# Head norms in an RWKV-7 and attention block: sums of squares of four column blocks as one group on four column tiles, inverse norms spread in pairs on row tiles

## The chip, the cores and the metric

The kernel runs on the 8 cores of one Trainium2 chip. Each core computes 64 of the 512 positions of the output. The time is the device time of one execution in microseconds, set by the slowest core. Engines are TensorE (PE; its weight loads are PEld), VectorE (DVE), ScalarE (ACT), GpSimd (POOL) and SyncE (SP), which issues most DMAs.

## The reference, cut to what matters

One layer of a streaming encoder: RMS norm, one combined input projection, sliding-window attention and RWKV-7 time mixing side by side, gated sum, output projection, feed-forward part. The change touches the norms of the RWKV keys, one for each head of 64 channels and each position:

```python
kk = heads(k * k_k)                                     # 16 heads of 64
kk = kk / jnp.maximum(jnp.sqrt(jnp.sum(kk * kk, axis=-1, keepdims=True)), 1e-12)
...
s_kk = einsum('bhij,bhj->bhi', S, -kk_t)
S = S * w_t + s_kk * (kk_t * a_t) + v_t * k_t
```

## The kernel before, in words

Channels lie on partitions and the 512 positions on the free axis. The 1024 key channels are 8 column blocks m = 0 to 7 of 128 channels, two heads in each. The stage around the change is a loop over m on every engine, each engine with its own written-out order, tied by semaphores.

- TensorE: for block m two low-rank products (decay into bank 1, learning rate into bank 2, on 64 rows of the array each, L578 and L580), then the k slab of 24 matmuls of 128x512 (L471, slab 1 + 2m, into bank 0), then the v slab of 24 (slab 2 + 2m, into bank 3). They are called slabs k0 to k7 and v0 to v7 here. A slab's weights are split into a high half (`whi`, ScalarE, L875) and a low half (`wlo`, VectorE, L1196), and the raw weights come by DMA on SyncE's queue (L277), where the four ring panels of the q projection are issued too, in block 3's turn.
- ScalarE: scales the k slab into `kS`, makes the exponentials of the summed decay, squares `kS * k_k` into `sq` (L951), moves the v slab out, and makes the tanh of the low-rank products. After block 3's and block 7's part it turns sums into inverse norms with Ln and Exp (L961, L963).
- VectorE: the shift of `kS` (L1247), `kp`, `be`, `bk` (L1259, L1261), `atl` (L1263), the low halves, the scan of the decay, and the multiplication of `atl` and `bk` by the inverse norms (`normed`, L1240 and L1241, counted by semaphore `bt`). `normed(m - 5)` runs at the end of block m's part for m from 5, `normed(3)` to `normed(5)` after the loop, `normed(6)` and `normed(7)` behind the first two score blocks' masks.
- `head_squares(m)` on TensorE (L561) adds block m's two sums over 64 channels into rows 2(m mod 4) and the next of bank 4, in an accumulation over four blocks, with one matmul of an 8-column 0/1 matrix `pick`. It stands in block m + 1 ahead of the k slab, the last one after the loop.
- `spread_norms(m)` on TensorE (L571) spreads a block's two inverse norms over 128 partitions, into bank 7 (even m) or 5 (odd m), with an 8-row 0/1 matrix `selT`. It stands between k and v slab of blocks 5, 6 and 7 (m = 0, 1, 2), after the loop (3), after the first q job (4, 5), and after the first and second score block (6, 7).
- After the loop TensorE makes the attention k and v (L600, L603), the first q job (L508) and eight score blocks (L631) with four transposes each (L639). VectorE masks each score block (L1296, L1297) and from the fifth on transposes into `Tt` (L1289). A triangular solve and the state recurrence (L811, L822, L1434) follow, then the gated sum and the feed-forward part, whose `panel` weights come by DMA.

GpSimd builds `pick` and `selT` at the start and then waits for the scaled x before it makes `hown` (L401).

Of the kernel before, what the change touches and what calls it, by code (L numbers as in the profile page):

```python
# [20 lines left out]
ACT = mybir.ActivationFunctionType  # L21
# [4 lines left out]
T = 512  # L26
D = 1024
KC = D // P
CH = 64
# [40 lines left out]
def build(nc, xT, w_in, cols, sinks, onehot, rel_bias, wdec, waaa, wgate, w_br, w_out, w_up, w_down, out):  # L70
    sems = {}

    def S(name):
        if name not in sems:
            sems[name] = nc.alloc_semaphore(name)
        return sems[name]

    def after(engine, name, value):

        if value > 0:  # L80
            engine.wait_ge(S(name), value)
# [3 lines left out]
    def at_kib(name, shape, kib, dt=F32):  # L85
        return nc.alloc_sbuf_tensor_at(name, [P] + shape, dt, offset=base + int(kib * 1024))
# [21 lines left out]
    atl = at_kib("atl", [KC, T], 102)  # L108
    vb = at_kib("vb", [KC, CH + T], 118)
    tmp = {n: at_kib("t_" + n, [T], 136 + 2 * i) for i, n in enumerate(  # L110
        ["kS", "tw", "cum", "", "eWi", "ta", "kp", "be", "sq"]) if n}
    inv8 = at_kib("inv8", [T], 154)
    eW1 = at_kib("eW1", [NCH, CH + 1], 156)
    pick = at_kib("pick", [4, 8], 207.25)
    selT = at_kib("selT", [4, 2, CH], 190)
    sqt, sqs, rst0 = at_kib("sqt", [KC, T], 102), at_kib("sqs", [T], 136), at_kib("rst0", [T], 188)
    masks0 = at_kib("masks0", [4, P], 148)
    beta = at_kib("beta", [BETA], 152)
# [55 lines left out]
    f = at_kib("f", [KF, CH], 34)  # L174
# [11 lines left out]
    def bank(b, n=1):  # L186
        return PS[:, T * b:T * (b + n)]
# [6 lines left out]
    def col(name, m):  # L194
        c = COL[name] if name in COL else name
        return par[:, c + m:c + m + 1]
# [143 lines left out]
    def _(pool):  # L340
        ms = nc.gpsimd.memset
# [9 lines left out]
        def keep(view, base_, pattern, mult, op=ALU.is_ge, fill=0.0):  # L351

            sel(out=view, in_=view, compare_op=op, fill=fill, base=base_, pattern=pattern,
                channel_multiplier=mult).then_inc(S("set"), 1)
            nm[0] += 1
            pool.wait_ge(S("set"), nm[0])
# [27 lines left out]
        for dst, src in ((fold, ident[:]), (m_strict, mstr), (m_incl, minc), (m_16, m16)):  # L384
            TT(dst[:], src[:, 0:CH], src[:, CH:P], ALU.add).then_inc(S("consts"), 1)

        ms(selT[0:8], 0.0).then_inc(S("set"), 1)
        nm[0] += 1
        pool.wait_ge(S("set"), nm[0])
        keep(selT[0:8], 0, [[-2, 4], [-1, 2], [0, CH]], 1, ALU.not_equal, 1.0)  # L390
        ms(pick[:], 0.0).then_inc(S("set"), 1)
        nm[0] += 1
        pool.wait_ge(S("set"), nm[0])
        sel_f = pick[:].rearrange("p a b -> p (a b)")
        ms(sel_f[0:64, 0:32:10], 1.0).then_inc(S("consts"), 1)
        ms(sel_f[64:128, 1:32:10], 1.0).then_inc(S("consts"), 1)
        pool.wait_ge(S("consts"), 7)

        ms(vb[:, :, 0:CH], 0.0)
# [66 lines left out]
    def _(pe):  # L466
        mm, tr = nc.tensor.matmul, nc.tensor.transpose
# [83 lines left out]
                slab_kc(1, 0, kc - 2)  # L551


        def head_squares(m):

            pe.wait_ge(S("sq"), m + 1)
            if m == 0:
                pe.wait_ge(S("consts"), 7)
            if m == 4:
                pe.wait_ge(S("ss"), 1)  # L560
            mm(bank(4)[0:8, :], pick[:, m % 4, :], tmp["sq"][:], start=(m % 4 == 0), stop=(m % 4 == 3)).then_inc(S("ss_mm"), 1)  # L561

        def spread_norms(m):

            g, i = m // 4, m % 2
            pe.wait_ge(S("inv"), 2 * g + 2)
            if m >= 2:
                pe.wait_ge(S("bt"), m - 1)
            if m == 0:
                pe.wait_ge(S("lora"), 2)  # L570
            mm(bank(7 - 2 * i), selT[0:8, m % 4].rearrange("p a b -> p (a b)"), inv8[0:8, :], start=True,  # L571
               stop=True).then_inc(S("inv_mm"), 1)

        for m in range(KC):
            pe.wait_ge(S("lora"), 3)
            pe.wait_ge(S("wl_in"), 32)
            after(pe, "tw", m)
            mm(bank(1), wl[0:64, P * m:P * m + P], tl[0:64, :], start=True, stop=True).then_inc(S("w_mm"), 1)  # L578
            after(pe, "ta", m)
            mm(bank(2), wl[64:128, P * m:P * m + P], tl[64:128, :], start=True, stop=True).then_inc(S("a_mm"), 1)  # L580
            if m > 0:

                head_squares(m - 1)
                pe.wait_ge(S("k_sh"), m)
                slab_mm(1 + 2 * m, 0)
            if m >= 5:
                spread_norms(m - 5)
            after(pe, "v_sc", m)
            after(pe, "v_sh", m)
            slab_mm(2 + 2 * m, 3)  # L590
        head_squares(KC - 1)
        spread_norms(3)


        pe.wait_ge(S("kvw_in"), 16 * 5)
# [2 lines left out]
        for g in range(2):  # L598
            for kc in range(KC):
                r = mm(bank(0)[:, P * g:P * g + P], kvw[:, kc, P * g:P * g + P], hown[:, kc, :], start=(kc == 0),  # L600
                       stop=(kc == KC - 1))
        for kc in range(KC):
            r = mm(bank(0)[:, 2 * P:3 * P], hown[:, kc, :], kvw[:, kc, 2 * P:], start=(kc == 0), stop=(kc == KC - 1))  # L603
# [1 line left out]

        run(Q_J, last=False)
        spread_norms(4)
        spread_norms(5)


        for i, (hh, C) in enumerate(head_half):
            if i >= 2:
                pe.wait_ge(S("sc_ev"), 2 * (i - 1))
            elif i == 0:
                pe.wait_ge(S("bt"), 4)
                pe.wait_ge(S("kv_ev"), 2)
                pe.wait_ge(S("tw"), KC)
            else:
                pe.wait_ge(S("ta"), KC)
                pe.wait_ge(S("v_sh"), KC)  # L620
            if i == 4:
                pe.wait_ge(S("bt"), KC)
            ps = bank(2 * (i % 2), 2)

            for oo in range(2):
                for mm_ in range(4):
                    for e in range(2):
                        o = (e + oo) % 2
                        m = 4 * hh + mm_
                        c0 = P * (4 * e + mm_)  # L630
                        r = mm(ps[64 * o:64 * o + 64, c0:c0 + P],  # L631
                               atl[64 * e:64 * e + 64, m, P * C + CH * o:P * C + CH * o + CH],
                               bk[64 * e:64 * e + 64, m, 2 * C + o, :], start=True, stop=True)
            r.then_inc(S("sc_mm"), 1)
            after(pe, "at_ev", i)
            if i == 0:
                pe.wait_ge(S("ss"), 2)
            for mm_ in range(4):
                r = tr(bank(4)[:, P * mm_:P * mm_ + P], atl[:, 4 * hh + mm_, P * C:P * C + P], ident[:])  # L639
            r.then_inc(S("atok_mm"), 1)  # L640
            if i < 2:
                spread_norms(6 + i)

        def piece(i):

# [38 lines left out]
        for mm_ in range(4):  # L684
            for hh in range(2):
                m = 4 * hh + mm_
# [43 lines left out]
        for u, (pair, k, s) in enumerate(units):  # L730
# [14 lines left out]
            else:  # L745
# [4 lines left out]
                for hh in range(2):  # L750
# [3 lines left out]
                    for x in range(32):  # L754
                        h, n, i = 8 * hh + x // 4, x // 2 % 2, x % 2
                        o, half = (i + s) % 2, (n + i) % 2
                        rows, cols_ = slice(64 * o, 64 * o + 64), slice(64 * half, 64 * half + 64)
# [108 lines left out]
    def _(act):  # L866
# [54 lines left out]
        def k_scaled(m):  # L921
            act.wait_ge(S("slab_mm"), 2 * m + 2)
            after(act, "at_k", m)
            A(tmp["kS"][:], bank(0), ACT.Copy, scale=col(OM_K, m)).then_inc(S("k_sc"), 1)
            w_hi(3 + 2 * m)

# [8 lines left out]
        for m in range(KC):  # L935
            if m == 0:

                act.wait_ge(S("rms0_mm"), 1)
                low_rank(0)
                k_scaled(0)  # L940
            act.wait_ge(S("cum"), m + 1)
            after(act, "bk_k", m)
            A(tmp["eWi"][:], tmp["cum"][:], ACT.Exp, scale=-1.0).then_inc(S("eWi"), 1)
            after(act, "at_k", m)
            after(act, "eW", m)
            A(eW1[:, :, 1:], tmp["cum"][:].rearrange("p (c t) -> p c t", c=NCH), ACT.Exp).then_inc(S("eW1"), 1)
            act.wait_ge(S("k_sh"), m + 1)
            after(act, "ss_mm", m)
            if m == 0:
                act.wait_ge(S("beta_out"), 16)  # L950
            A(tmp["sq"][:], tmp["kS"][:], ACT.Square, scale=col("k_k", m)).then_inc(S("sq"), 1)  # L951
            act.wait_ge(S("slab_mm"), 2 * m + 3)
            A(vb[:, m, CH:], bank(3), ACT.Copy, scale=col(OM_V, m)).then_inc(S("v_sc"), 1)
            w_hi(4 + 2 * m)
            if m + 1 < KC:
                low_rank(m + 1)
                k_scaled(m + 1)
            if m % 4 == 3:

                act.wait_ge(S("ss"), m // 4 + 1)  # L960
                A(inv8[0:8, :], inv8[0:8, :], ACT.Ln).then_inc(S("inv"), 1)  # L961
                act.wait_ge(S("inv"), 2 * (m // 4) + 1)
                A(inv8[0:8, :], inv8[0:8, :], ACT.Exp, scale=-0.5).then_inc(S("inv"), 1)  # L963

        act.wait_ge(S("kv_mm"), 1)
        A(flat(kd), bank(0)[:, 0:2 * P], ACT.Copy).then_inc(S("kv_ev"), 1)
# [197 lines left out]
    def _(dve):  # L1164
# [78 lines left out]
        for m in range(KC):  # L1243
# [26 lines left out]
            if 4 + 2 * m < NSLAB:  # L1270
                w_low(4 + 2 * m)
            if m % 4 == 3:
                dve.wait_ge(S("ss_mm"), m + 1)
                after(dve, "inv_mm", m - 3)
                TS(inv8[0:8, :], bank(4)[0:8, :], 1e-24, None, ALU.max).then_inc(S("ss"), 1)
            if m >= 5:
                normed(m - 5)
        for m in range(3, 6):
# [314 lines left out]
```

## Time and profile before

| what | value |
|---|---|
| median of 3 runs | 511.81 us (508.9 to 518.78) |
| profiled execution, its own time | 510.89 us |
| its span, slowest core (core 0) | 509.1 us |
| spans of the 8 cores | 500.3 to 509.1 us |
| TensorE busy | 442.2 us, 87% of the span |
| VectorE, ScalarE, GpSimd busy | 234.1, 157.6, 52.6 us |
| mean granted TensorE clock, core 0 | 0.927 |

A granted clock of 1.00 is 2.4 GHz, one of 0.50 is 1.2 GHz. Busy shares are means over stages with different limits, so the stage of the head norms is read by itself.

### The profile page before, as it was taken

The numbers are of one execution on the slowest core, as the hardware profiler recorded it, in microseconds if no ns is written. First come the engines' busy times: TensorE is split into PE (matmuls) and PEld (weight loads), VectorE is DVE, ScalarE is ACT, GpSimd is POOL, SyncE is SP. The second block draws the span as 40 slices with busy tenths as digits, with TensorE's granted clock in tenths as the row PEclk, the third lists the DMA queues.
The fourth block names the chain that finished last, engine by engine and source line by source line (L and its number), as shares of the span: only waits on it lengthen the run. The fifth ranks groups of instructions, "written<-read, shape, count | busy, mean of one in ns | idle before, by whom it ended". The sixth has DMA issues, their size and how long they took to land.

```text
span 509.1 us, 9950 instructions; the slowest of 8 cores (500.3 to 509.1 us)
## 1 busy us (share of the span) xinstructions
PE 442.2 (87%) x4374; PEld 294.7 (58%) x4374; DVE 234.1 (46%) x357; ACT 157.6 (31%) x260; POOL 52.6 (10%) x91
## 2 busy tenths in 40 slices
PE   0399999999999988929999999999987968999774
PEld 0175777666675853518777767899975433444121
DVE  3768666566764899983422221144444141010003
ACT  3626444643351210370141111266630021120001
POOL 7011111010110000480000000002100000000000
PEclk9999999989999998966999986789995896999999
DMA  8836564333006139851364324580009999999970
GB/s 204 171 66 140 135 181 129 78 84 81 2 1 161 53 69 271 244 169 34 97 183 133 114 86 126 150 286 3 1 14 319 300 335 299 322 321 322 319 274 25
DMA packets 61242, 80.19 MB, mean 158 GB/s; under 512 B 7632, under 2 KB 29552, under 8 KB 61200
## 3 DMA queue, kind: packets, MB, share of 16 engines
q1 hardware_dynamic: 58272, 77.31, 51.1%
q10 hardware_dynamic: 2928, 2.26, 2.7%
q8 instruction: 34, 0.56, 0.5%
q14 instruction: 8, 0.07, 0.0%
HBM read 78.22 MB, written 1.05 MB: 156 GB/s over the span
## 4 chain that ended last, share of the span: by engine, by line
PE 70%; DVE 15%; DMA 8%; ACT 3%; issue 3%; ACTq 0%; SPq 0%; DVEq 0%
PE PS L508 17%; PE PS L471 17%; PE PS L671 8%; DMA panel<-w_down 6%; PE PS L523 4%; PE PS L811 3%; PE PS L822 2%; PE PS L631 2%; DVE stmp L1313 2%; PE PS L758 2%; DMA xs<-xT 2%; DVE Tt L1289 2%; DVE XX L1332 2%; PE PS L798 2%; PE PS L571 2%
## 5 line engine op out<-in xcount | busy, mean ns | idle before, releaser
L471 PE MATMUL PS<-r1h,whi 128*128 128x512 f32 x136 | 56.5, 416 | 7.8 <-DVE r1l L1186 6.1
L882 ACT ACTIVATE ytmp<-PS 128x512 f32<-128x512 f32 (+2 forms) x25 | 14.6, 584 | 131.7 <-PE PS L508 123.3
L471 PE MATMUL PS<-r1l,whi 128*128 128x512 f32 x136 | 55.0, 404 | 0.0
L471 PE MATMUL PS<-r1h,wlo 128*128 128x512 f32 x136 | 54.6, 402 | 0.0
L508 PE MATMUL PS<-ring,hown 128*64 128x128 f32 (+3 forms) x252 | 48.4, 421 | 4.2 <-DMA ring<-w_in 4.2
L471 PEld LDWEIGHTS PS<-r1h,whi 128*128 128x128 f32 x136 | 26.6, 195 | 23.9 <-issue 17.6
L508 PE MATMUL PS<-panel,f 128*64 128x512 f32 x128 | 29.9, 600 | 8.0 <-DMA panel<-w_down 7.9
L508 PE MATMUL PS<-panel,hf 128*64 128x512 f32 x128 | 32.0, 649 | 1.7 <-issue 1.7
L508 PEld LDWEIGHTS PS<-ring,hown 128*64 128x64 f32 (+1 forms) x252 | 17.9, 140 | 22.3 <-issue 19.0
L523 PEld LDWEIGHTS PS<-fold,ytmp 128*128 128x128 f32 x176 | 23.5, 210 | 11.8 <-issue 9.7
L471 PEld LDWEIGHTS PS<-r1h,wlo 128*128 128x128 f32 x136 | 26.7, 196 | 5.9
L471 PEld LDWEIGHTS PS<-r1l,whi 128*128 128x128 f32 x136 | 26.8, 197 | 5.1
L523 PE MATMUL PS<-fold,ytmp 128*128 128x64 f32 x176 | 26.3, 300 | 0.7 <-ACT ytmp L882 0.7
L671 PE MATMUL PS<-XX,Asc 64*64 64x64 f32 (+1 forms) x512 | 17.2, 225 | 9.3 <-DVE lg L1343 9.2
L508 PEld LDWEIGHTS PS<-panel,f 128*64 128x64 f32 x128 | 8.4, 136 | 27.1 <-issue 13.2
L1487 DVE TENSOR_REDUCE ssq<-sqo 128x64 f32<-128x256 f32 x6 | 3.4, 588 | 43.8 <-ACT sqo L1160 35.5
L671 PEld LDWEIGHTS PS<-XX,Asc 64*64 64x64 f32 (+1 forms) x512 | 15.1, 138 | 13.8 <-issue 13.3
L1523 DVE TENSOR_TENSOR f<-rl 128x512 f32<-128x512 f32 x4 | 2.8, 693 | 41.8 <-ACT rl L1153 41.8
L1196 DVE TENSOR_TENSOR wlo<-raw,whi 128x1024 fp32r<-128x1024 f32 x17 | 20.7, 1218 | 0.2 <-ACT whi L875 0.2
L508 PEld LDWEIGHTS PS<-panel,hf 128*64 128x64 f32 x128 | 9.5, 148 | 18.6 <-issue 18.2
L1434 DVE TENSOR_TENSOR S<-PS,SV 64x512 f32<-64x512 f32 x14 | 9.5, 679 | 21.8 <-PE PS L822 21.8
L671 PEld LDWEIGHTS PS<-Q,XX 64*64 64x64 f32 (+1 forms) x512 | 14.6, 130 | 7.2 <-issue 7.1
(235 smaller groups left out, 764.6 us busy)
## 6 DMA issues: line engine op xcount, KB each, us to landing
ring<-w_in SPq DMA_DIRECT2D x32, 512.0 KB, 5.6
panel<-w_up SPq DMA_DIRECT2D x16, 1024.0 KB, 18.9
panel<-w_down SPq DMA_DIRECT2D x16, 1024.0 KB, 17.0
raw<-w_in SPq DMA_DIRECT2D x17, 512.0 KB, 4.8
ring<-w_br SPq DMA_DIRECT2D x8, 512.0 KB, 4.0
panel<-w_br SPq DMA_DIRECT2D x4, 1024.0 KB, 8.6
panel<-w_out SPq DMA_DIRECT2D x4, 1024.0 KB, 14.0
xs<-xT SPq DMA_DIRECT2D x4, 512.0 KB, 8.7
```

The source lines that it names most:

```text
L471: r = mm(bank(bank_), w[:, n % 2, kc, :], x[:, kc, :], start=(kc == 0 and k == 0), stop=(kc == KC - 1 and k == 2))
L508: r = mm(acc[rows, cs], lhs(kc), buf[:, i, cs], start=(kc < step), stop=(kc >= kcs - step and q1 == 4))
L523: r = mm(bank(1 if j in LATE_HALF else 5)[0:m, c0:c0 + CH], ytmp[j % 2][0:k, i:i + m], rhs, start=True, stop=True)
L571: mm(bank(7 - 2 * i), selT[0:8, m % 4].rearrange("p a b -> p (a b)"), inv8[0:8, :], start=True, stop=True).then_inc(S("inv_mm"), 1)
L631: r = mm(ps[64 * o:64 * o + 64, c0:c0 + P], atl[64 * e:64 * e + 64, m, P * C + CH * o:P * C + CH * o + CH], bk[64 * e:64 * e + 64, m, 2 * ...
L671: r = mm(bank(2 * s + hh)[out_, n * i:n * i + n], lhsT, rhs, start=True, stop=True)
L758: r = mm(bank(2 * i, 2)[cols_, CH * h:CH * h + CH], RA[2 * pair + i][rows, h, cols_], XT[rows, 2 * pair + i, h, :], start=True, stop=True)
L798: r = tr(bank(2 + 3 * hh)[:, P * mm_:P * mm_ + P], vb[:, 4 * hh + mm_, CH * c:CH * c + P], ident[:])
L811: r = mm(bank(3 + hh)[0:64, CH * i:CH * i + CH], UL[c // 2][c % 2][:, h, :], SV[c % 2][:, h, :], start=True, stop=True)
L822: r = mm(bank(3 + hh)[0:64, CH * i:CH * i + CH], BK[c % 2][:, h, :], UV[c % 2][:, h, :], start=True, stop=True)
L882: A(ytmp[j % 2][0:k, 0:ncol], bank(6 + j % 2)[0:k, 0:ncol], ACT.Copy).then_inc(S("job_ev"), 1)
L1196: TT(wlo[:, n % 2], raw[:, n % 2], whi[:, n % 2].bitcast(F32), SUB).then_inc(S("w_lo"), 1)
```

## The change

`head_squares` is issued for four blocks together: block m's squares stay in a buffer of their own (`sq[0]` to `sq[3]`), and four matmuls with the same 32-column `pick` (only columns 0 and 1 hold ones) write partitions 32j to 32j + 31 of bank 4, j = m mod 4. There is no accumulation any more. The groups stand in block 4 ahead of the k slab and after the loop. VectorE's maximum and ScalarE's Ln and Exp then work on all 128 partitions instead of 8. `spread_norms` is issued for two blocks together: two matmuls with 32 rows of `selT` each, from partitions 32j on, into banks 7 and 5. The pairs are (0, 1) in block 5, (2, 3) in block 7, (4, 5) after the first q job, (6, 7) after the first score block, and a pair waits for both banks to be free. On ScalarE the square no longer waits for the block before to be summed. GpSimd builds `selT` with four selects of 128x128 instead of one of 8x512.

```diff
-    selT = at_kib("selT", [4, 2, CH], 190)
+    sq = [at_kib(f"sq{j}", [T], k) for j, k in enumerate((152, 142, 198, 200))]
+    pick = at_kib("pick", [32], 207.25)
+    selT = at_kib("selT", [2, CH], 190)
...
-        keep(selT[0:8], 0, [[-2, 4], [-1, 2], [0, CH]], 1, ALU.not_equal, 1.0)
+        for j in range(4):
+            keep(selT[:], -32 * j, [[-1, 2], [0, CH]], 1, ALU.not_equal, 1.0)
...
-        def head_squares(m):
+        def head_squares(g):
-            pe.wait_ge(S("sq"), m + 1)
+            pe.wait_ge(S("sq"), 4 * g + 4)
...
-            mm(bank(4)[0:8, :], pick[:, m % 4, :], tmp["sq"][:], start=(m % 4 == 0), stop=(m % 4 == 3)).then_inc(S("ss_mm"), 1)
+            for j in range(4):
+                r = mm(bank(4)[32 * j:32 * j + 32, :], pick[:], sq[j][:], start=True, stop=True)
+            r.then_inc(S("ss_mm"), 1)
...
-        def spread_norms(m):
+        def spread_norms(m0):
+            pe.wait_ge(S("inv"), 2 * (m0 // 4) + 2)
+            after(pe, "bt", m0)
+            for i in range(2):
+                rows = slice(32 * (m0 % 4 + i), 32 * (m0 % 4 + i) + 32)
+                mm(bank(7 - 2 * i), selT[rows].rearrange("p a b -> p (a b)"), inv8[rows, :], start=True,
+                   stop=True).then_inc(S("inv_mm"), 1)
...
-                head_squares(m - 1)
+                if m == 4:
+                    head_squares(0)
...
-            if m >= 5:
+            if m in (5, 7):
                 spread_norms(m - 5)
...
-        head_squares(KC - 1)
-        spread_norms(3)
+        head_squares(1)
...
         spread_norms(4)
-        spread_norms(5)
...
-            if i < 2:
-                spread_norms(6 + i)
+            if i == 0:
+                spread_norms(6)
...
+            after(act, "sq", m)
             A(tmp["kS"][:], bank(0), ACT.Copy, scale=col(OM_K, m)).then_inc(S("k_sc"), 1)
...
-            after(act, "ss_mm", m)
+            after(act, "ss_mm", m // 4)
...
-                A(inv8[0:8, :], inv8[0:8, :], ACT.Ln).then_inc(S("inv"), 1)
+                A(inv8[:], inv8[:], ACT.Ln).then_inc(S("inv"), 1)
...
-                dve.wait_ge(S("ss_mm"), m + 1)
+                dve.wait_ge(S("ss_mm"), m // 4 + 1)
```

## Rows read from the trace of the kernel before

**Rows 1.** Spans by core, with the mean granted clock.
```profile
core 0: 509.1 us, clock 0.927
core 1: 500.3 us, clock 0.945
```

**Rows 2.** Chain of waits, core 0, 40 to 185 us: start, us, what.
```profile
49.03 11.13 PE PS L471 x48
...
61.22 0.95 PE PS L561 x2
...
88.50 5.68 PE PS L471 x24
...
111.00 1.05 PE PS L571 x2
...
132.15 0.62 PE PS L578
...
157.73 1.91 PE PS L571 x4
```

**Rows 3.** Timeline of TensorE ahead of slabs k1 and k5: start, duration, operation, [idle before].
```profile
47.53 1.02 PE L561 MATMUL PS<-t_sq,pick 128*8 128x512 f32 x2
...
49.03 0.47 PE L471 MATMUL PS<-r1h,whi 128*128 128x512 f32 x1 [0.48 <-DVE wlo L1196]
...
101.43 1.02 PE L561 MATMUL PS<-t_sq,pick 128*8 128x512 f32 x2 [0.77 <-ACT t_sq L951]
103.72 0.71 PE L471 MATMUL PS<-r1h,whi 128*128 128x512 f32 x1 [1.27 <-DVE wlo L1196]
```

**Rows 4.** Timeline of TensorE, the first q job.
```profile
154.08 3.65 PE L508 MATMUL PS<-ring,hown 128*64 128x512 f32 x16
```

**Rows 5.** Timeline of TensorE, low-rank products of block 6.
```profile
117.65 0.69 PE L578 MATMUL PS<-tl,wl 64*128 64x512 f32 x1
117.66 0.69 PE L580 MATMUL PS<-tl,wl 64*128 64x512 f32 x1
...
118.71 1.02 PE L561 MATMUL PS<-t_sq,pick 128*8 128x512 f32 x2
```

**Rows 6.** Timelines of VectorE, SyncE's queue and ScalarE around the split weights.
```profile
59.74 1.22 DVE L1196 TENSOR_TENSOR wlo<-raw,whi 128x1024 fp32r<-128x1024 f32 x1
...
74.15 0.37 SPq L277 DMA_DIRECT2D raw<-w_in  x1
...
81.83 1.06 ACT L875 ACTIVATE whi<-raw 128x1024 fp32r<-128x1024 f32 x1
```

**Rows 7.** DMA issues, 74 to 75 us: count, KB, us to landing.
```profile
raw<-w_in SPq DMA_DIRECT2D x1, 512.0 KB, 7.7
```

**Rows 8.** Timeline of VectorE, second half of the scaling of block 1.
```profile
138.41 0.68 DVE L1241 TENSOR_TENSOR bk<-bk,PS 128x512 f32<-128x512 f32 x1
```

**Rows 9.** Timeline of VectorE: scaling of block 4, mask of the fifth score block.
```profile
158.82 0.69 DVE L1240 TENSOR_TENSOR atl<-atl,PS 128x512 f32<-128x512 f32 x1 [7.05 <-PE PS L571]
...
171.74 0.69 DVE L1296 TENSOR_TENSOR Asc<-PS,m_strict 128x512 f32<-128x512 f32 x1 [0.82 <-PE PS L631]
```

**Rows 10.** Timeline of ScalarE, Exp on 8 and on 128 partitions.
```profile
99.09 0.63 ACT L963 ACTIVATE inv<-inv 8x512 f32<-8x512 f32 x1
99.63 0.61 ACT L943 ACTIVATE t_eWi<-t_cum 128x512 f32<-128x512 f32 x1
```

**Rows 11.** Timeline of GpSimd, the first operation after its set-up.
```profile
30.81 2.33 POOL L401 TENSOR_TENSOR hown<-xs,par 128x1024 f32<-128x1024 f32 x1 [18.43 <-DVE xs L1182]
```

**Rows 12.** Windows, core 0: length, busy time and count by engine, granted clock, DMA share, GB/s.
```profile
104.00:105.00 1.00, 1.00 (x3) 0.80 (x3) 1.00 (x1) 0.04 (x1) 0.00 (x0) 0.50 0.13 15
...
107.00:108.00 1.00, 1.00 (x5) 0.79 (x5) 0.00 (x0) 0.00 (x0) 0.00 (x0) 0.90 0.32 95
```

**Rows 13.** Waits of SyncE's queue, 340 to 400 us: total, times, longest.
```profile
SPq L333 <- PE PS L811: 50.1, 1, 50.1
```

**Rows 14.** The page's groups, matmuls of the last projection: busy, mean ns, idle before.
```profile
L508 PE MATMUL PS<-panel,f 128*64 128x512 f32 x128 | 29.9, 600 | 8.0 <-DMA panel<-w_down 7.9
```

More of the change, by code:

```diff
@@ L110, in build @@
     tmp = {n: at_kib("t_" + n, [T], 136 + 2 * i) for i, n in enumerate(
-        ["kS", "tw", "cum", "", "eWi", "ta", "kp", "be", "sq"]) if n}
+        ["kS", "tw", "cum", "", "eWi", "ta", "kp", "be"]) if n}
+    sq = [at_kib(f"sq{j}", [T], k) for j, k in enumerate((152, 142, 198, 200))]
     inv8 = at_kib("inv8", [T], 154)
     eW1 = at_kib("eW1", [NCH, CH + 1], 156)
-    pick = at_kib("pick", [4, 8], 207.25)
-    selT = at_kib("selT", [4, 2, CH], 190)
+    pick = at_kib("pick", [32], 207.25)
+    selT = at_kib("selT", [2, CH], 190)
     sqt, sqs, rst0 = at_kib("sqt", [KC, T], 102), at_kib("sqs", [T], 136), at_kib("rst0", [T], 188)
@@ L385, in _ @@
             TT(dst[:], src[:, 0:CH], src[:, CH:P], ALU.add).then_inc(S("consts"), 1)
-        ms(selT[0:8], 0.0).then_inc(S("set"), 1)
+        ms(selT[:], 0.0).then_inc(S("set"), 1)
         nm[0] += 1
         pool.wait_ge(S("set"), nm[0])
-        keep(selT[0:8], 0, [[-2, 4], [-1, 2], [0, CH]], 1, ALU.not_equal, 1.0)
+        for j in range(4):
+            keep(selT[:], -32 * j, [[-1, 2], [0, CH]], 1, ALU.not_equal, 1.0)
         ms(pick[:], 0.0).then_inc(S("set"), 1)
@@ L393, in _ @@
         pool.wait_ge(S("set"), nm[0])
-        sel_f = pick[:].rearrange("p a b -> p (a b)")
-        ms(sel_f[0:64, 0:32:10], 1.0).then_inc(S("consts"), 1)
-        ms(sel_f[64:128, 1:32:10], 1.0).then_inc(S("consts"), 1)
+        ms(pick[0:64, 0:1], 1.0).then_inc(S("consts"), 1)
+        ms(pick[64:128, 1:2], 1.0).then_inc(S("consts"), 1)
         pool.wait_ge(S("consts"), 7)
@@ L551, in _ @@
                 slab_kc(1, 0, kc - 2)
-        def head_squares(m):
-            pe.wait_ge(S("sq"), m + 1)
-            if m == 0:
+        def head_squares(g):
+            pe.wait_ge(S("sq"), 4 * g + 4)
+            if g == 0:
                 pe.wait_ge(S("consts"), 7)
-            if m == 4:
+            else:
                 pe.wait_ge(S("ss"), 1)
-            mm(bank(4)[0:8, :], pick[:, m % 4, :], tmp["sq"][:], start=(m % 4 == 0), stop=(m % 4 == 3)).then_inc(S("ss_mm"), 1)
-        def spread_norms(m):
[L565 to L572, printed above, removed]
+            for j in range(4):
[8 more added lines that the diff above has]
+                   stop=True).then_inc(S("inv_mm"), 1)
         for m in range(KC):
@@ L947, in _ @@
             act.wait_ge(S("k_sh"), m + 1)
-            after(act, "ss_mm", m)
+            after(act, "ss_mm", m // 4)
             if m == 0:
                 act.wait_ge(S("beta_out"), 16)
-            A(tmp["sq"][:], tmp["kS"][:], ACT.Square, scale=col("k_k", m)).then_inc(S("sq"), 1)
+            A(sq[m % 4][:], tmp["kS"][:], ACT.Square, scale=col("k_k", m)).then_inc(S("sq"), 1)
             act.wait_ge(S("slab_mm"), 2 * m + 3)
@@ L960, in _ @@
                 act.wait_ge(S("ss"), m // 4 + 1)
-                A(inv8[0:8, :], inv8[0:8, :], ACT.Ln).then_inc(S("inv"), 1)
+                A(inv8[:], inv8[:], ACT.Ln).then_inc(S("inv"), 1)
                 act.wait_ge(S("inv"), 2 * (m // 4) + 1)
-                A(inv8[0:8, :], inv8[0:8, :], ACT.Exp, scale=-0.5).then_inc(S("inv"), 1)
+                A(inv8[:], inv8[:], ACT.Exp, scale=-0.5).then_inc(S("inv"), 1)
         act.wait_ge(S("kv_mm"), 1)
@@ L1272, in _ @@
             if m % 4 == 3:
-                dve.wait_ge(S("ss_mm"), m + 1)
+                dve.wait_ge(S("ss_mm"), m // 4 + 1)
                 after(dve, "inv_mm", m - 3)
-                TS(inv8[0:8, :], bank(4)[0:8, :], 1e-24, None, ALU.max).then_inc(S("ss"), 1)
+                TS(inv8[:], bank(4), 1e-24, None, ALU.max).then_inc(S("ss"), 1)
             if m >= 5:
```

## The prediction

> **What bounds the kernel now.** I read the spans by core first, because the time is that of the slowest core. Core 0 is slowest with 509.1 us and core 1 needs 500.3 us [rows 1]. The profiled execution took 510.89 us, so 1.79 us lie around the span. The median of the three runs shown is 511.81 us (0.9 us above the profiled one), and the lowest is 508.9 us. The sum below is made against 510.89 us. A change under 2%, about 10.2 us, is what a measurement of this kernel can hardly tell from no change.
>
> Next I read the chain of waits between 40 and 185 us, where all the touched work lies [rows 2]. It is nearly all TensorE. The k and v slabs of one column block m are 48 matmuls in 11.13 us, then come the two low-rank products (1.06 us together), then one sum of squares (0.95 us), then the next block. The reader is to see three more things in these rows: the spreads of the inverse norms are on the chain too (1.05 us each, or 1.91 us for two in a row), slab k4 starts at 88.50 us, and slab v6 ends at 132.15 us, where the low-rank products of block 7 begin.
>
> The TensorE rows before slab starts then show where a removed matmul gives nothing [rows 3]. At block 1 the sum of squares runs at 47.53 us, and the slab behind it starts at 49.03 us, released by VectorE's low half. At block 5 the same happens (101.43 us, then a slab at 103.72 us, released by the low half, after 1.27 us of idleness).
>
> **Sums of squares.** Before there are eight, one per block, each of two matmul records, 0.95 us on the chain [rows 2]. After there are two groups, one at block 4 (same place as the old fourth one) and one after the loop (same place as the old eighth). The other six go. Two of these, before blocks 1 and 5, lie inside waits for VectorE [rows 3] and give 0. Four, before blocks 2, 3, 6 and 7, are on the chain: 4 x 0.95 = 3.8 us.
>
> Each of the two groups now holds four matmuls of 128 x 32 weights on four column tiles. No row of before has four column tiles. From one side: the q job's matmuls alternate between two column tiles of 64, and 16 records of 512 columns took 3.65 us, 0.23 us each, against 0.475 us for a record of the sum of squares that runs alone (0.95 / 2). So two column tiles overlap fully, with two different streams [rows 4]. If four do, a group costs 0.95 us plus the small offsets between tiles. The two row tiles of the low-rank products start 0.01 us apart [rows 5]. From the other side: if the tiles are served one after another, a group costs 4 x 0.95 = 3.8 us, 2.85 us more. Below 0.95 us it can't come, as each tile still streams 512 columns twice. I take 1.05 us, near the row with two column tiles: a loss of 2 x 0.1 = 0.2 us against the old fourth and eighth. The Trainium skill (TensorE: Matmul & The Clock Gate, Measured speedup vs the span model) gives 2.38 times for three column tiles and 3.07 times for four row tiles of 512 columns; as an estimate from that page a group would cost 3.8 / 3.07 = 1.24 us and the whole change would give 0.4 us less. No run shown here has four tiles, so nothing yet decides between the two.
>
> **Spreads.** Before there are eight, 1.05 us each. After there are four pairs, on neighbouring row tiles of 32 and into different banks. The nearest row is the pair of low-rank products on two row tiles of 64: their four records start at 117.65 us and the next operation at 118.71 us, so two matmuls cost 1.06 us [rows 5], as one spread does now. The other bound is 2.1 us, no overlap. I take 1.06 us. The pair at block 5 stands where spread 0 stood: 0. Spread 1 at block 6 goes: 1.05. The pair at block 7 stands for spread 2: 0. Spread 3 after the loop goes: 1.05. Spreads 4 and 5 (1.91 us) become one pair: 0.85. Spread 7 goes: 1.05. Together 4.0 us before new waits.
>
> **What comes late next.** (a) The low half for slab k4 at block 4. Its chain is the raw weights (DMA), the high half (ScalarE), exponentials, VectorE's four products, the low half. The raw block is issued at 74.15 us behind ring panels, lands 7.7 us later, at 81.85 us, and ScalarE's high half starts at 81.83 us, the moment it lands [rows 6, 7]. That DMA is queued behind others whose trigger (the low half of block 1) does not move, so I let it land at the same time. TensorE is 1.9 us earlier there (blocks 2 and 3). From 81.83 us on: exponentials to 83.4 us, then bk, bk, atl and the low half (0.65 + 0.65 + 0.65 + 1.2 us) end near 86.7 us, usable at 86.8. TensorE gets there at 88.50 - 1.9 + 0.1 = 86.7 us. The wait is 0.1 us; the gain at slab k4 is 1.9 - 0.1 - 0.1, about 1.7 us. If the DMA lands later than before it is that much more.
>
> (b) The pair at block 7 needs both banks free, so it waits for the scaling of block 1 where spread 2 waited only for block 0. On VectorE that scaling ends at 139.1 us, 6.9 us after slab v6 ends (132.15 us on the chain) [rows 2, 8]. TensorE now reaches the pair 1.06 + 5.68 = 6.7 us after that slab's end. Cost 0.25 us. Queued behind it on TensorE is slab v7, for which all else is ready.
>
> (c) Pair 6, 7 is issued after score block 0 and waits for the scaling of blocks 4 and 5, which starts when pair 4, 5 has landed. Let T be the start of pair 4, 5 (157.7 us before) [rows 2]. VectorE scales blocks 4 and 5 in 4 operations, one every 0.6 us (the first 0.69 us long, at 158.82 us) [rows 9], from T+1.15 to T+3.6 us. TensorE has done pair, scores and transposes by T+3.2 us and stands 0.5 us. Carried on in VectorE's and TensorE's order, with 0.6 us an operation and 2.1 us a score block, the fifth score block's mask starts at T+12.7 us against T+14.08 us before (171.74 us) [rows 9]. So of the 1.9 us that spreads 5 and 7 free, 1.4 remain. From that row on VectorE has no idle time (mask, mask, transpose in turn), so nothing is won or lost further on in this stage.
>
> (d) Slab k5 keeps its hole. The inverse norms' Ln and Exp with their table loads stay where they are on ScalarE. Ln and Exp over 128 partitions cost what they cost over 8: Exp took 0.63 us on 8 x 512 and 0.61 us on 128 x 512 [rows 10]; I count 0. The square no longer waits for the last sum, and the new wait of the kS copy for the square before it is met long before (both on ScalarE, in order): 0. The set-up on GpSimd gets three more selects with their waits; what follows them there waits 18.43 us for the scaled x [rows 11], so up to 6 us for each select is hidden: 0. Without that cover all of it would stand ahead of the first block.
>
> (e) Where a removed sum of squares was cover. Slab k2 needs its low half, which ends at 59.74 + 1.22 = 60.96 us, and the slab before it ends at 60.16 us [rows 2, 6]. The delay from a low half's end to a slab's start is 0.13 us (48.90 to 49.03 us), so it is ready at 61.09 us; the two low-rank products occupy TensorE until 61.22 us. The slack was 1.1 us and is now 0.13 us. It holds at 0, but a low half 0.3 us later would cost 0.2 us a block. Blocks 3, 6 and 7 repeat this pattern with slacks of 0.1 to 0.5 us.
>
> **Sum.** 3.8 - 0.2 - 0.1 for squares and their first wait, + 1.05 + 1.05 - 0.25 for spreads 1 and 3, + 1.4 for spreads 5 and 7: 6.75 us, call it 6.7. Does it reach the end? After the scores VectorE's chain runs on without a gap, and all the later work is shifted as a whole. The last stage waits for DMA of w_down, 7.9 us at its matmuls [rows 14], but those transfers begin only when the sync queue is released by the recurrence (its wait of 50.1 us ends with a product there, L811) [rows 13], so they begin 6.7 us earlier too. 510.89 - 6.7 = 504.2 us.
>
> **Rivals.**
> 1. The small tiles share poorly. Against it: the rows with two tiles of either kind. For it: four streams of 128 partitions at once are not shown. If four column tiles run as fast as two (1.9 us a group), the loss is 2 x 0.85 us: 506 us.
> 2. The other side: small tiles are served strictly one after another, column and row tiles. Then a group of squares costs 3.8 us and a pair 2.1 us. The sum is 6.7 - 2 x 2.75 - 4 x 1.05 = -3.0 us: 514 us, slower. It turns slower once the two kinds together add more than 6.7 us. The overlap in [rows 4, 5] speaks against it.
> 3. The clock. The hole before slab k5 now has no sum of squares in its middle, so TensorE idles 3.1 us in one piece instead of 0.77 and 1.27 us. Already before the granted clock was 0.50 (1.2 GHz) from 104 us on, and 0.90 in the stretch from 107 us [rows 12], and a slab's matmuls then came every 0.43 us instead of every 0.23 us (8 of them, 1.6 us). If half clock lasts for the whole slab of 24, that is 24 x 0.2 = 4.8 us against 1.6 us now: 3.2 us lost, 507.4 us. For it: the longer idle. Against it: the clock was nearly back in the stretch from 107 us, while slab k5 still ran [rows 12].
> 4. The slowest core is not a matter of this stage. Core 1 ended 8.8 us before core 0 at a clock of 0.945 against 0.927 [rows 1]. If another core draws the lower clock in the later stages, the time moves by up to some 4 us either way: 500 to 508 us.
> 5. More than forecast: no new wait appears and the tiles cost nothing: 3.8 + 4.0 = 7.8 us: 503 us. With a lucky clock 500 us.
>
> **How the numbers follow.** Chances: forecast as summed (503 to 506 us) 0.5; rival 1 0.15; rival 3 0.12; rival 4 upwards 0.08, downwards 0.07; rival 5 0.04; rival 2 0.04. The predicted time is 504.2 us. The range must leave out no more than 0.2: from 500 us (rival 4 downwards) to 510 us (rivals 1, 3 and 4 added in part, with the 0.9 us between profiled run and median). Faster by over 2% means under 501.6 us: the lower half of rivals 4 and 5, 0.07. Slower by over 2% means over 522 us; only rival 2 with a bad clock gets near, 0.03. The rest, 0.90, is within 2%.
>
> **What the new profile would show.** Right: sum-of-squares groups of eight records with the next operation about 1.05 us after the first, spread pairs 1.06 us, slab k2 start one 0.95 us earlier and k1 not at all, slab k4 about 1.7 us earlier, k5 the same, v7 about 4.4 us, first score block about 6.2 us, the fifth 6.7 us. Wrong: a group near 3.8 us, a matmul of 0.43 us all through slab k5, a wait for the low half of k2, k3, k6 or k7 (e), or a gain at 180 us that is not there at 380 us.

## The result and the profile after

The changed kernel takes 502.8 us (median of 4 runs, 502.6 to 504.0) against 510.36 us (median of 4, lowest 508.87). The ratio is 0.9863, with a 95% interval of 0.9837 to 0.9889: 7.0 us faster (5.7 to 8.3), inside 2%. Forecast were 504.2 us and 6.7 us; the median itself lies just under the band of 503 to 506 us that the prediction gave a chance of 0.5, and 0.5 us of that is the lower median of the kernel before (510.36 us, where the sum started from 510.89). The profiled execution took 504.0 us with a span of 501.6 us on core 2. Executions in which the cores of a die held a lower clock (up to 547 us) are left out of all ratios, and in the profile of the run e7_ring_later below, where cores 2 to 5 did, only cores 0, 1, 6 and 7 are read.

The chain of waits of core 2 after the change (start, us, what), which answers to [rows 2]:

```profile
60.98 11.16 PE PS L472 x48
72.14 0.62 PE PS L579
...
73.20 11.12 PE PS L472 x48
...
85.38 0.99 PE PS L563 x8
86.38 5.68 PE PS L472 x24
...
108.92 1.06 PE PS L572 x4
...
141.69 1.00 PE PS L563 x8
```

Between the 48 matmuls at 73.20 us and those before them nothing but the low-rank pair is left, 1.06 us. A group of four sums, eight records, holds the chain for 0.99 us, where one sum of two records held it for 0.95 us. A pair of spreads, four records, holds it for 1.06 us, where one spread held it for 1.05 us. So both kinds of tiles overlap almost fully.

TensorE's timeline on the same core shows the slab starts that answer to [rows 3], and the wait that step (b) named:

```profile
48.13 0.47 PE L472 MATMUL PS<-r1h,whi 128*128 128x512 f32 x1 [1.43 <-DVE wlo L1197]
...
60.98 0.47 PE L472 MATMUL PS<-r1h,whi 128*128 128x512 f32 x1 [0.63 <-DVE wlo L1197]
...
134.90 1.13 PE L572 MATMUL PS<-inv,selT 32*128 32x512 f32 x4 [0.34 <-DVE bk L1242]
```

The first is slab k1, which still waits for its low half, now with all the idle time in one piece. The second is slab k2, and it waits too: the slack of step (e) was too small on this core. The third is pair 2, 3, which waits for the scaling of block 1.

Because a whole stage can be compared core by core, I took from each core's timeline the starts of ScalarE's copy of every k slab (`kS`), of its copy of slab v7 and of VectorE's masks. Microseconds between them; "before" and "predicted change" stand beside the changed kernel, and a single value holds on all 8 cores to 0.05 us:

```
stretch                     before   after                        measured  predicted
kS 0 to kS 1                12.6     12.6 (13.5 on cores 6, 7)    0          0
kS 1 to kS 2                13.16    12.18 on 4 cores,            -0.98     -0.95
                                     12.9, 13.2, 13.7, 14.0 on the others
kS 2 to kS 3                13.16    12.18                        -0.98     -0.95
kS 3 to kS 4                13.12    13.16                        +0.04     +0.2
kS 4 to kS 5                16.8-9   15.3 x2, 16.9 x3, 18.0 x3    mixed      0
kS 5 to kS 6                14.43    13.46                        -0.97     -0.95
kS 6 to kS 7                14.43    12.18                        -2.25     -2.0
kS 7 to copy of v7           6.71     7.14                        +0.43     +0.25
copy of v7 to first mask    14.68    13.58                        -1.10     -0.95
first to fifth mask         10.44     9.25                        -1.19     -1.4
```

Without the stretch kS 4 to kS 5 this is 7.0 us less on a core where slabs k1 and k2 are not late, against 6.75 us predicted. With that stretch and the late slabs counted, the median of the 8 cores from the first `kS` to the fifth mask went from 129.6 to 123.7 us, 5.9 us less.

The clock rows that answer to [rows 12] split by core. Core 0, then core 1, then core 2 (length, busy time and count by engine, granted clock, DMA share, GB/s):

```profile
100.00:101.00 1.00, 0.72 (x3) 0.67 (x4) 0.96 (x3) 0.60 (x2) 0.00 (x0) 1.00 0.00 0
101.00:102.00 1.00, 1.00 (x6) 0.80 (x6) 1.00 (x2) 0.00 (x0) 0.00 (x0) 1.00 0.48 101
```

```profile
101.00:102.00 1.00, 0.62 (x2) 0.55 (x3) 0.96 (x3) 0.71 (x2) 0.00 (x0) 0.50 0.00 0
102.00:103.00 1.00, 1.00 (x4) 0.81 (x3) 1.00 (x2) 0.00 (x0) 0.00 (x0) 0.50 0.46 71
```

```profile
102.00:103.00 1.00, 1.00 (x6) 0.77 (x5) 1.00 (x2) 0.00 (x0) 0.00 (x0) 0.84 0.18 23
103.00:104.00 1.00, 1.00 (x4) 0.80 (x3) 1.00 (x3) 0.00 (x0) 0.00 (x0) 0.50 1.13 292
```

Core 0 keeps 2.4 GHz through the hole and does slab k5 at full speed (15.3 us from kS 4 to kS 5). Core 1 comes back at 1.2 GHz (18.0 us). Core 2 starts the slab at 2.4 GHz and falls to 1.2 GHz some matmuls later (16.9 us), as the kernel before does.

The end is reached too. The recurrence still releases SyncE's queue, as in [rows 13], and w_down is still waited for, as in [rows 14]. First the queue's wait, then the page's group (busy, mean ns, idle before):

```profile
SPq L334 <- PE PS L811: 48.9, 1, 48.9
```

```profile
L509 PE MATMUL PS<-panel,f 128*64 128x512 f32 x128 | 30.1, 601 | 10.0 <-DMA panel<-w_down 10.0
```

Medians over the cores of the later milestones moved by 6.3 us (first softmax input `lg`, 226.2 to 219.9 us) and 7.0 us (last state update, 369.2 to 362.2 us). The spans of single cores moved by 2.1 to 15.1 us, as each core meets a lower clock in other places: the stretch from `lg` to the first state update takes 106.3 to 113.9 us before and 106.1 to 111.2 us after, with no order by core. The slowest core of each profile had a long one, 113.9 us (core 0) and 110.9 us (core 2).

### The profile page after: what moved, and what is told of

Its sections match the earlier page's. It is cut to its first block, busy times and chain, and to the rows that moved or that the text cites. A ratio compares the mean times of both kernels' runs of the same rounds, so it can differ in the third digit from the quotient of the medians.

```text
span 501.6 us, 9949 instructions; the slowest of 8 cores (492.8 to 501.6 us)
## 1 busy us (share of the span) xinstructions
PE 429.7 (86%) x4374; PEld 291.0 (58%) x4374; DVE 234.2 (47%) x357; ACT 157.3 (31%) x260; POOL 55.5 (11%) x94
## 3 DMA queue, kind: packets, MB, share of 16 engines
HBM read 78.22 MB, written 1.05 MB: 158 GB/s over the span
## 4 chain that ended last, share of the span: by engine, by line
PE 64%; DVE 18%; DMA 10%; ACT 4%; issue 3%; SPq 0%; DVEq 0%; ACTq 0%
PE PS L509 17%; PE PS L472 13%; PE PS L671 8%; DMA panel<-w_down 6%; PE PS L524 4%; PE PS L811 3%; PE PS L822 3%; DVE stmp L1314 2%; PE PS L631 2%; PE PS L758 2%; DVE Tt L1290 2%; DVE XX L1333 2%; DMA xs<-xT 2%; DMA raw<-w_in 2%; DVE XS L1317 2%
## 5 line engine op out<-in xcount | busy, mean ns | idle before, releaser
L472 PE MATMUL PS<-r1h,whi 128*128 128x512 f32 x136 | 56.1, 412 | 11.2 <-DVE r1l L1187 6.1
L509 PE MATMUL PS<-panel,hf 128*64 128x512 f32 x128 | 30.4, 621 | 1.7 <-issue 1.7
L509 PEld LDWEIGHTS PS<-panel,hf 128*64 128x64 f32 x128 | 9.2, 143 | 17.3 <-issue 16.9
```

What stands on the lines that cost most here:

```text
L472: r = mm(bank(bank_), w[:, n % 2, kc, :], x[:, kc, :], start=(kc == 0 and k == 0), stop=(kc == KC - 1 and k == 2))
L509: r = mm(acc[rows, cs], lhs(kc), buf[:, i, cs], start=(kc < step), stop=(kc >= kcs - step and q1 == 4))
```

## Experiments

All ratios are against the kernel before on the same chip.

**e1_squares_only.** Spreads single, in their old places, on the new `selT` rows.

```diff
-            for i in range(2):
-                rows = slice(32 * (m0 % 4 + i), 32 * (m0 % 4 + i) + 32)
+            rows = slice(32 * (m % 4), 32 * (m % 4) + 32)
...
-            if m in (5, 7):
+            if m >= 5:
```

> Only the sums of squares are grouped on four column tiles; the spreads stay single and at their old places. Own theory (the sum's terms are independent): four removed sums at 0.95 us less 0.3 us, so 3.5 us less than before, about 506.9 us; from the first kS copy to the fifth score mask 126.1 us against 129.6 us before. Rival (the two parts only pay together, because one removes the slack that the other uses): under 2 us gained here.

Ratio 0.988 (0.9845 to 0.9915), about 6.1 us. Without kS 4 to kS 5 the stage is 4.7 us shorter, not 3.5. Two removed sums before kS 4, one each before kS 6 and kS 7, gave 0.98 us each as expected. What I had not expected is first to fifth mask at 9.67 us (six cores) instead of 10.44. TensorE's timeline of core 5 shows why:

```profile
154.90 1.13 PE L575 MATMUL PS<-inv,selT 32*128 32x512 f32 x4
155.96 1.59 PE L636 MATMUL PS<-bk,atl 64*64 64x128 f32 x32
```

Spreads 4 and 5 are issued one after the other with a wait that is already met, and they now read different row tiles. So they overlap (1.06 us for both, 1.91 us before) though nobody paired them. The interval of the time gained, 4.3 to 7.9 us, holds these 4.7 us. From kS 4 to kS 5 five cores were at 15.3 us and three at 18.0, against 16.85 before; whether that gave the rest is not shown.

**e2_pairs_only.** Each sum at its old place, alone on its column tile.

```diff
-            for j in range(4):
-                r = mm(bank(4)[32 * j:32 * j + 32, :], pick[:], sq[j][:], start=True, stop=True)
+            j = g % 4
+            mm(bank(4)[32 * j:32 * j + 32, :], pick[:], sq[j][:], start=True, stop=True).then_inc(S("ss_mm"), 1)
...
-                if m == 4:
-                    head_squares(0)
+                head_squares(m - 1)
```

> Only the spreads are paired; each block's sum of squares stays at its old place as one matmul, on its own column tile. Own theory: spreads 1, 3, 5 and 7 at 4.0 us less 0.5 us for the wait of pair 6, 7, so 3.5 us less than before, about 506.9 us; first kS copy to fifth mask 126.1 us. The wait for the scaling of block 1 does not show here, since the sum of squares of block 6 still covers it. Rival (the added waits on both banks eat the gain): 1 us or less gained.

Ratio 0.9908 (0.9881 to 0.9934), 4.7 us; first `kS` to fifth mask 126.0 us (median), 3.6 us less, as expected. kS 7 to the copy of v7 is 6.72 us as before: with the sum of block 6 in place, pair 2, 3 does not wait. kS 6 to kS 7 fell by 1.29 us for one removed spread, more than its 1.05 us on the chain.

The two parts gave 4.7 and 3.6 us, together 8.3, and the whole change 7.0. Of the difference, 0.8 us is for spreads 4 and 5, which both parts contain, and 0.43 us for the wait of pair 2, 3, which neither has alone; 0.1 us is left over.

**e3_one_tile.** The order of the changed kernel, the tile of the one before.

```diff
-                r = mm(bank(4)[32 * j:32 * j + 32, :], pick[:], sq[j][:], start=True, stop=True)
+                r = mm(bank(4)[0:8, :], pick[:, j, :], sq[j][:], start=(j == 0), stop=(j == 3))
...
-                mm(bank(7 - 2 * i), selT[rows].rearrange("p a b -> p (a b)"), inv8[rows, :], start=True,
+                mm(bank(7 - 2 * i), selT[0:8, m0 % 4 + i].rearrange("p a b -> p (a b)"), inv8[0:8, :], start=True,
```

> The order and the waits of the changed kernel, but all on one tile as before the change: the four sums of squares of a group accumulate one after another into 8 rows, and the two spreads of a pair read the same 8 rows. Own theory (the gain is the tiles' overlap, not the grouping): a group takes 3.8 us instead of 1.0, a pair 1.9 to 2.1 us instead of 1.1, of which the wait of pair 6, 7 hides some 0.5 us; 8.5 us more than the changed kernel, about 511.5 us, no faster than before. Rival (grouping alone is the gain, fewer switches between shapes and fewer semaphores): within 3 us of the changed kernel, 503 to 506 us.

Ratio 1.0068 (1.0041 to 1.0096): 3.5 us slower than before, median 513.25 us. The chain of waits of its core 7:

```profile
84.12 3.53 PE PS L563 x8
...
111.32 1.91 PE PS L571 x4
...
138.16 1.95 PE PS L571 x4
...
145.78 3.53 PE PS L563 x8
```

The same eight records that take 0.99 us on four tiles take 3.53 us on one, and a pair of spreads 1.91 us instead of 1.06. Without kS 4 to kS 5 the stage is 7.8 us longer than the changed kernel's. So the gain is the overlap. Grouping alone gains nothing in that stage, which is 0.8 us longer than before: two sums are now on the chain that the waits before slabs k1 and k5 had hidden. This accounts for only part of the 3.5 us. On cores 1, 4 and 6 the stretch from kS 7 to the copy of v7 took another 1.6 us (9.6 against 8.0 us), with a mean granted clock of 0.72 from 139 to 145 us, where cores 0 and 7 had 1.00, and three cores were at 18.0 us from kS 4 to kS 5; how much of the 3.5 us such stretches make is not shown. This kernel does what rival 2 describes, for which 3.0 us slower than before had been worked out.

**e4_fill_hole and e10_fill_again** (the same kernel twice) and **e9_after_again** (the changed kernel again, beside the second of them).

```diff
+                if m == 5:
+                    pe.wait_ge(S("sq"), 5)
+                    mm(bank(6)[0:32, :], pick[:], sq[0][:], start=True, stop=True)
```

> The changed kernel with one extra matmul at the place of the old fifth sum of squares, in the hole ahead of slab k5; its result goes to an unused bank. Own theory (what the hole costs is set by the clock that TensorE is granted after it, and the old sum in its middle made that alike on all cores): kS copy of block 4 to that of block 5 is 16.8 to 16.9 us on nearly all cores, as before the change and in the run with the pairs only, instead of one of 15.3, 16.9 and 18.0 us. Time as the changed kernel, 502 to 504 us. Rival (the three values come from the arrival of the cores, not from what TensorE does in the hole): the three values stay mixed.

> The changed kernel once more, beside the next one on the same chip, for the clock ahead of slab k5. If what TensorE does in the hole decides the clock: kS copy of block 4 to that of block 5 is again mixed over the cores between 15.3, 16.9 and 18.0 us. If the three values are chance of a run: all cores may be alike here. Time 502.5 to 504 us.

> The kernel with the extra matmul in the hole once more. If the matmul in the hole keeps the clock up (15.3 us on all cores in its first run, where 16.9 us was expected), it is 15.3 us on all cores again and the kernel is about 1.5 us faster than the changed one. If it only makes the cores alike: one value on all cores, 15.3 or 16.9 us. If it was chance: mixed values and no difference in time.

kS 4 to kS 5 by core:

```
before            16.77 to 16.87 x8
e1_squares_only   15.3 x5  18.0 to 18.1 x3
e2_pairs_only     15.3  16.9 x7
changed kernel    15.3 x2  16.9 x3  18.0 x3
e9_after_again    15.3 x4  17.9 to 18.1 x4
e7_ring_later     15.3 x3  18.0 (cores 0, 1, 6, 7)
e4_fill_hole      15.3 x8
e10_fill_again    15.3 x8
```

The value expected for e4, 16.9 us, was wrong; that it is the same on all cores was right, and it repeated. Ratios are 0.9809 (0.977 to 0.9848) and 0.9843 (0.9807 to 0.9879), medians 501.14 and 500.8 us. The changed kernel beside the second took 502.2 and 505.0 us. The intervals overlap with the changed kernel's own (0.9837 to 0.9889), so a gain in time from the extra matmul is not shown; what is shown is the stretch of the stage. TensorE on core 0 of the repetition, and a clock row behind it:

```profile
97.49 1.05 PE L588 MATMUL PS<-sq,pick 128*32 128x512 f32 x2 [0.77 <-ACT sq L955]
99.78 0.47 PE L472 MATMUL PS<-r1h,whi 128*128 128x512 f32 x1 [1.24 <-DVE wlo L1200]
```

```profile
100.00:101.00 1.00, 1.00 (x5) 0.80 (x5) 0.98 (x1) 0.11 (x1) 0.00 (x0) 1.00 0.17 39
```

The idle pieces are those of [rows 3], 0.77 and 1.24 us, and the clock stays at 1.00 behind them. So one matmul in the hole, whose result nothing uses, goes with a granted clock of 1.00 on 16 of 16 cores, while in the two profiles of the changed kernel it fell on 10 of 16 (rival 3, in part). Why the kernel before and e2, with idle pieces of the same length, lost 1.6 us on nearly all cores (8 of 8, and 7 of 8) stays open: their sums in the blocks ahead also differ, and no run here separates that. What the matmul in the hole does to the clock is thus seen in this kernel only.

**e5_roots_later.** Ln and Exp of blocks 0 to 3 behind block 5's low-rank tanh.

```diff
             if m + 1 < KC:
                 low_rank(m + 1)
-                k_scaled(m + 1)
-            if m % 4 == 3:
+            if m in (4, 7):
+                g = m // 7
...
+            if m + 1 < KC:
+                k_scaled(m + 1)
```

> The changed kernel with Ln and Exp of blocks 0 to 3 moved on ScalarE from ahead of block 4's exponentials to behind the low-rank tanh of block 5. Own theory (the hole ahead of slab k5 is these two operations with their table loads, and the clock falls because of the hole): kS copy of block 4 to that of block 5 falls from 15.3 to 18.0 us, by core, to about 12.3 us on all cores, the granted clock stays at 1.00, and the time falls by 3 to 5 us to about 498.5 us. Rival (the hole only moves, because the first pair then waits for Exp, or VectorE is the limit there): less than 1 us gained.

Ratio 0.978 (0.9748 to 0.9812), median 497.75 us: 11.2 us less than before, some 4 to 5 less than the changed kernel. kS 4 to kS 5 is 12.18 us on all 8 cores, against 15.3 us on the cores of the changed kernel that kept their clock and 16.9 or 18.0 us on those that did not: 3.1 us is the hole, the rest the clock. ScalarE on core 0:

```profile
99.17 1.28 ACT L961 ACT_TABLE_LOAD   x1
100.46 0.63 ACT L961 ACTIVATE inv<-inv 128x512 f32<-128x512 f32 x1
101.11 1.28 ACT L963 ACT_TABLE_LOAD   x1
102.41 0.63 ACT L963 ACTIVATE inv<-inv 128x512 f32<-128x512 f32 x1
103.10 0.69 ACT L925 ACTIVATE t_kS<-PS,par 128x512 f32<-128x512 f32 x1
```

The 3.9 us now lie where ScalarE otherwise waits for slab k5. They also confirm step (d): Exp on 128 partitions takes the 0.63 us of [rows 10].

**e8_before_roots_later.** The same move on the kernel before.

> The kernel before with only Ln and Exp moved on ScalarE as in the run of that on the changed kernel. Own theory: the hole goes here too, kS copy of block 4 to that of block 5 falls from 16.85 to about 13.15 us on all cores (0.95 us more than the 12.18 us on the changed kernel, since the old fifth sum now lies on the chain), and the time falls by some 3.7 us to about 506.3 us; the change is then worth 8.5 us instead of 7, because it takes a sum off the chain that the hole used to cover. Rival (the move pays only with the grouped sums): less than 1 us gained.

Ratio 0.9938 (0.9912 to 0.9965), 3.2 us, and kS 4 to kS 5 is 13.16 us on all cores. With both kernels freed of the hole, the first `kS` to the fifth mask takes 126.0 and 118.1 us: the change is then worth 7.9 us there (8.5 expected), since the sum before slab k5 has no wait left to hide in.

**e7_ring_later.** The four ring panels in block 5's turn (`if m == 5:` for `if m == 3:`).

> The changed kernel with the q job's four ring panels issued on SyncE's queue in block 5's turn instead of block 3's. It tests step (a), that raw weights of slab k4 land late behind them. Own theory: ScalarE's waits for raw weights between 70 and 95 us go to zero, but kS copy of block 3 to that of block 4 stays 13.16 us, as VectorE's low half had slack left; time within 1 us of the changed kernel. Rival (the landing is what set the start of slab k4): 13.16 us falls by 0.1 to 0.2 us, and cores with late landings gain more.

kS 3 to kS 4 is 13.16 us on cores 0, 1, 6 and 7, as in the changed kernel. On those cores only one wait for raw weights is left between 38 and 110 us, 0.2 us on core 6; in the changed kernel core 1 had waited 0.9 us. Ratio 0.9857 (0.9793 to 0.9922), no difference from the changed kernel that can be told.

**e6_all_three.** Both moves, and pair 6, 7 behind the second score block (`if i == 1:`, its scalings one block later on VectorE).

> The changed kernel with Ln and Exp moved as in the run of that, the ring panels issued in block 5's turn, and the pair 6, 7 behind the second score block instead of the first, so that it does not wait for the scaling of blocks 4 and 5. Own theory: the 0.55 us wait ahead of the pair goes, the scaling of blocks 6 and 7 still lies ahead of the fifth score block, so first to fifth mask falls from 9.25 to about 8.7 us; together with the moved Ln and Exp about 497.3 us. Rival (VectorE is full between first and fifth mask, so the wait of TensorE costs nothing): 9.2 to 9.3 us, no faster than the run with Ln and Exp moved.

First to fifth mask is 8.7 us on 6 of 8 cores (9.0 and 10.0 on the other two), where e5 had 9.2 us on all: the wait of 0.55 us ahead of the pair is gone, and on the six all of it is gained. Ratio 0.9756 (0.9723 to 0.979), median 496.7 us, the fastest kernel here, 12.4 us less than before. The step from e5 to e6 in time, 1 us, is less than these runs can tell.

## Why the prediction was right, point by point, and where it was off

- **Sums on the chain.** Right. Four gave 0.97 to 0.98 us each, the one before k1 nothing.
- **Cost of a group.** 1.05 us taken, 0.99 us measured. From kS 3 to kS 4 a group costs 0.04 us more than a single sum, where 0.1 plus a wait of 0.1 us had been counted. The estimate from the Trainium skill (TensorE: Matmul & The Clock Gate, Measured speedup vs the span model), 1.24 us from its 3.07 times for four row tiles, was too high here: against the 3.53 us of e3 the four column tiles are 3.6 times faster.
- **Spreads.** The pair at 1.06 us was right. A removed spread between two slabs was worth 1.29 us (e2); the 1.05 us of the chain undersized it by 0.24 us. In the kernel before, the spread started 0.32 us after the slab's last matmul, and the next slab's second matmul 0.33 us after its first, where matmuls inside a slab start every 0.23 us; that makes 0.2 us of it.
- **Step (a), the low half of slab k4.** This step failed, without harm: it counted a wait of 0.1 us, and none is seen. Two readings in it were wrong. First, ScalarE's high half at 81.83 us [rows 6] did not start on the landing but behind ScalarE's own `kS` copy:

```profile
81.08 0.69 ACT L924 ACTIVATE t_kS<-PS,par 128x512 f32<-128x512 f32 x1 [4.93 <-PE PS L471]
```

  Second, the DMA's issue did move. Counted from the first `kS` it came 0.9 us earlier (core 1: 73.37 - 41.39 us before, 72.74 - 41.70 us after). The raw weights were then late for ScalarE on four cores (0.6 to 0.9 us), yet kS 3 to kS 4 is 13.16 us on all eight. On core 2, where ScalarE waited 0.57 us, the low half ended at 85.12 us, and slab k4 started at 86.38 us:

```profile
83.90 1.22 DVE L1197 TENSOR_TENSOR wlo<-raw,whi 128x1024 fp32r<-128x1024 f32 x1
```

- **Step (b).** The wait at pair 2, 3 is there, for the reason given. It cost 0.43 us, not 0.25: this term of the sum was undersized.
- **Step (c).** The wait at pair 6, 7 is there, 0.55 us against 0.5 predicted; first to fifth mask gained 1.19 us, not 1.4. e6 shows that it was a true cost. TensorE on core 5 of the changed kernel:

```profile
154.12 1.13 PE L572 MATMUL PS<-inv,selT 32*128 32x512 f32 x4 [0.55 <-DVE bk L1242]
```

- **Step (e).** I said the slack at k2 would hold, and on two cores it did not. I had priced VectorE and left out the DMA in front of it. On core 4 the raw weights of slab k2 landed late:

```profile
55.59 1.06 ACT L875 ACTIVATE whi<-raw 128x1024 fp32r<-128x1024 f32 x1 [1.65 <-DMA raw<-w_in]
```

```profile
60.65 0.47 PE L472 MATMUL PS<-r1h,whi 128*128 128x512 f32 x1 [0.95 <-DVE wlo L1197]
```

  (ScalarE, then TensorE of that core.) It gave back all of the 0.98 us. Core 2 lost 0.7 us in the same way. In the kernel before, a landing 0.3 us late on core 2 cost nothing. It comes and goes: of the later runs, e1, e4, e9 and e10 show it on at most one core, by 0.1 us, and e3 and e6 on one and two. The two other slow cores, 6 and 7, had their first slabs at a granted clock of 0.81.
- **The clock (rival 3).** Half right. I gave it 0.12 and a loss of 3.2 us. Against the kernel before, it takes 1.1 us on three cores, is as before on three, and gives 1.6 us back on two. The slowest core of the profile, core 2, was one of those as before, so what the clock did to the time is not shown.
- **Nothing lost behind the stage.** Right as far as can be told: the medians of the cores moved by 5.9 us from the first `kS` to the fifth mask, 6.3 us at `lg` and 7.0 us at the last state update. Rival 4 (another core draws the lower clock) is seen in the single spans, 2.1 to 15.1 us shorter.

The stage without kS 4 to kS 5 and the time both came out 7.0 us shorter, and this close a match is luck: the time has an interval of 5.7 to 8.3 us, and the clock and the late slabs, which are not in the 7.0 us of the stage, differ by core. Terms of up to 0.25 us were off in both directions, and they nearly cancelled.

## What to carry to other kernels

A small matmul alone between large ones cost about 1 us here, and four on different column tiles, or two on different row tiles, cost about what one did. Count only those that no wait hides, and remember that grouping without the tiles made this kernel slower. When a fill is removed, price the slack of every engine and transfer that it covered, the DMA at the head of the chain too. A hole that shows in the chain of waits can be worth more than half of the edit beside it: moving two ScalarE operations with their table loads gave 4 to 5 us on top of the 7.0 us, as it also kept the clock up.

## What the runs showed of the hardware that was not expected

- Four column tiles of 128 x 32 with four different streams of 512 fp32 columns took 0.99 us, the same eight records on one tile 3.53 us.
- Two spreads issued in a row overlapped as soon as they read different row tiles (1.06 us for both, 1.91 us on one).
- The granted clock behind the hole of about 3 us took one of three courses by core, and with one matmul of 1.05 us inside the hole it stayed at 1.00 on 16 of 16 cores (e4, e10). Without it the clock fell on 10 of 16 cores of the changed kernel, and in the kernel before, which has a sum of squares at that place, it fell to 0.50 on all 8.
